# Two modulation panels per pair of the first norm with the pair multiplied at once, and three weight panels sharing the pairs behind every norm

## The diff under test

The first 16 modulation panels are taken as shift, scale, shift, scale and so on, through a ring of eight units in place of four. After each two of them the pair of blocks that they belong to is modulated, split and multiplied, while the next panels load; SyncE loads 12 units of the main weight among them. Behind all four norms three column panels share the pairs in place of two: the third takes two PSUM banks of the small jobs (4 and 5). The pairs of units that ride are placed by lists of granules (`RIDES`) in place of equal steps from granule 2, and two FFN modulation panels ride in the shared part in place of one. Cut to its core:

```diff
 ADA_PANELS = 6 * D // 256
-ADA_ALONE = 16
-RIDE, RIDING, RIDE_FIRST = (5, 7), (24, 16), (16, 72)
+ADA_START = 16
+RIDE_FIRST = (16, 72)
+RIDES = [[26 + k * 220 // 47 for k in range(48)], [26 + k * 216 // 31 for k in range(32)]]
 FFN_RIDING, FFN_FIRST = (32, 8), (40, 88)
 
 
-SHARED = [(panel, k) for k in range(6) for panel in range(2)] + [(panel, k) for panel in range(2) for k in (6, 7)]
+SHARED = [(panel, k) for k in range(6) for panel in range(3)] + [(panel, k) for panel in range(3) for k in (6, 7)]
 PLAIN = [(panel, k) for panel in range(2) for k in range(8)]
...
+        def ada_slot(slot):
+            return (RAWA, RAWB, RAWC, RAWC)[slot // 2][:, slot % 2 + (2 if slot >= 6 else 0)]
...
-                sp.dma_start(tile, unit_of(w_ada, i * step + a)).then_inc(ada_loaded[slot], 16)
+                sp.dma_start(ada_slot(slot), unit_of(w_ada, i * step + a)).then_inc(ada_loaded[slot], 16)
 
             sp.wait_ge(c_in, 16)
-            for u in range(4):
-                sp.dma_start(RAW[:, u], unit_of(w_ada, u)).then_inc(raw_loaded[u], 16)
-            with sp.Fori(1, ADA_ALONE) as i:
-                for u in range(4):
-                    sp.wait_ge(ada_used, i * 4 + (u - 3))
-                    sp.dma_start(RAW[:, u], unit_of(w_ada, i * 4 + u)).then_inc(raw_loaded[u], 16)
+            u = 0
+            for j in range(8):
+                for a in range(8 * j, 8 * j + 8):
+                    ada(a % 8, a, after=a - 7 if j else None)
+                while u < (2, 4, 5, 7, 8, 10, 11, 12)[j]:
+                    main(u)
+                    u += 1
             for l in range(DEPTH):
                 m, a = l * UNITS, 4 * RIDE_FIRST[l]
-                for u in range(4):
-                    if l == 0:
-                        sp.wait_ge(ada_used, 4 * ADA_ALONE - 3 + u)
-                    main(m + u)
-
-                def panels(n, i=0):
-
-
-                    step, u = 4 * RIDE[l], m + 4
-                    for j in range(4):
-                        for k in range(RIDE[l]):
-                            main(u, i, step)
-                            u += 1
-                            if k in (0, RIDE[l] // 2 + (1 - l)):
-                                for v in range(2):
-                                    unit = n + 4 * j + v + (2 if k else 0)
-                                    new = l == 0 and isinstance(i, int) and unit < a + 2
-                                    ada(v, unit, i, 16, None if new else unit if unit == a else unit - 1)
-
-                if l == 0:
-                    panels(a)
-                    with sp.Fori(1, RIDING[l] // 4) as i:
-                        panels(a, i)
-                else:
-                    with sp.Fori(0, RIDING[l] // 4) as i:
-                        panels(a, i)
-                for u in range(4 + RIDING[l] * RIDE[l], 127):
-                    main(m + u)
+                if l:
+                    for u in range(4):
+                        main(m + u)
+                rides = RIDES[l]
+                k = 0
+                for u in range(4 if l else 12, 128):
+                    while k < len(rides) and (u == 127 or (rides[k - 1] + 1 if k else rides[0] - 6) < 2 * u - 11):
+                        for v in range(2):
+                            ada(v, a + 2 * k + v, after=a + 2 * k + (v - 1 if k else 0 if l else v - 6))
+                        k += 1
...
                 ps = PS[:, 2 * pr:2 * pr + 2]
-                if kind == "lx":
+                if kind == "lx" and i == 2:
+                    ps = PS[:, 4:6]
+                    A(XE[:, 4:6, 3:259], ps[:, :, SP], ACT.Copy).then_inc(pair_free[pr], 1)
+                    for j in range(2):
+                        A(XE[:, 4 + j:5 + j, 259:347].rearrange("p j (b k) -> p j b k", k=11)[:, :, :, 3:11],
+                          ps[:, j:j + 1, SS].rearrange("p j (b k) -> p j b k", k=TS), ACT.Copy).then_inc(freed(f"lx{j}", l), 1)
+                    signal(xe_ready)
...
+            def modulated_hi(l, n, sc, sh, i):
+
+
+                act.wait_ge(hn_f32, l * 32 + 16 * n + 2 * i + 2)
+                s = i % 3 * 2
+                for j in range(2):
+                    c = 2 * i + j
+                    A(NT[:, s + j, SP], NT[:, s + j, SP], ACT.Identity, scale=MOD[:, sc + c, 0:1], bias=MOD[:, sh + c, 0:1])
+                drain()
+                A(HH[:, 2 * i:2 * i + 2], NT[:, s:s + 2], ACT.Copy).then_inc(hn_hi, 1)
...
                 A(SQ[:, 4 * k:4 * k + 4], X[:, 4 * k:4 * k + 4], ACT.Square).then_inc(sq_ready, 1)
-            for k in range(ADA_ALONE):
-                ada_rows(k)
-                if k == ADA_ALONE // 2:
-                    root("ss1", 0)
-            his(0, 0, 0, LOOK)
+            root("ss1", 0)
+            ahead[0] = 0
+            for j in range(8):
+                ada_rows(2 * j)
+                ada_rows(2 * j + 1)
+                modulated_hi(0, 0, SC1, SH1, j)
+                upto(0, 3 * j)
 
             for l in range(DEPTH):
-                ahead[0] = LOOK
-                hn_his(l, 0, SC1, SH1)
+                if l:
+                    ahead[0] = LOOK
+                    for i in range(8):
+                        modulated_hi(l, 0, SC1, SH1, i)
+                        if i >= 2:
+                            upto(l, 3 * i - 3)
 
...
-                hn_his(l, 1, SC2, SH2)
+                for i in range(8):
+                    modulated_hi(l, 1, SC2, SH2, i)
+                    if i == 3:
+                        ada_rows(FFN_FIRST[l])
+                    if i >= 2:
+                        his(l, 0, G_FFN + 3 * i - 2, 3)
...
-                layer, panel = n // ADA_PANELS, n % ADA_PANELS
+                layer, panel = n // ADA_PANELS, n % ADA_PANELS if n >= ADA_START else n % 2 * 8 + n // 2
...
+            def modulate(l, n, sc, sh, i):
+
+
+                c, nt = 2 * i, NT[:, i % 3 * 2:i % 3 * 2 + 2]
+                V.tensor_tensor(nt, X[:, c:c + 2], RS[:].unsqueeze(1).broadcast_to([P, 2, T]), ALU.mult)
+                drain()
+                nt = nt[:, :, SS].rearrange("p j (b k) -> p j b k", k=TS)
+                V.tensor_tensor(nt, nt, MOD[:, sc + c:sc + c + 2, 1:9].unsqueeze(3).broadcast_to([P, 2, NS, TS]), ALU.mult)
+                drain()
+                V.tensor_tensor(nt, nt, MOD[:, sh + c:sh + c + 2, 1:9].unsqueeze(3).broadcast_to([P, 2, NS, TS]), ALU.add)
+                signal(hn_f32, 2)
...
+            def modulated_lo(l, n, i):
+
+                dve.wait_ge(hn_hi, l * 16 + 8 * n + i + 1)
+                V.tensor_tensor(HL[:, 2 * i:2 * i + 2], NT[:, i % 3 * 2:i % 3 * 2 + 2], HHf[:, 2 * i:2 * i + 2],
+                                ALU.subtract).then_inc(hn_ready, 2)
...
             dve.wait_ge(x_in, 64)
-            for k in range(ADA_ALONE):
-                ada_sum(ADA_T2, k)
-                if k == ADA_ALONE // 2:
-                    rms(0, "ss1", 0)
-            los(0, 0, 0, LOOK)
+            rms(0, "ss1", 0)
+            ahead[0] = 0
+            for j in range(8):
+                ada_sum(ADA_T2, 2 * j)
+                ada_sum(ADA_T2, 2 * j + 1)
+                scale_by(0, SC1 + 2 * j, C_N1 + 2 * j, 2)
+                drain()
+                modulate(0, 0, SC1, SH1, j)
+                modulated_lo(0, 0, j)
+                upto(0, 3 * j)
+            drain()
 
             for l in range(DEPTH):
                 par = PAR[:, l, :]
                 if l:
+                    scale_by(l, SC1, C_N1)
                     rms(l, "ss1", 2 * l)
-                scale_by(l, SC1, C_N1)
-                drain()
-                ahead[0] = LOOK
-                apply_norm(l, 0, SC1, SH1)
+                    ahead[0] = LOOK
+                    for i in range(8):
+                        modulate(l, 0, SC1, SH1, i)
+                        if i:
+                            modulated_lo(l, 0, i - 1)
+                        if i >= 2:
+                            upto(l, 3 * i - 3)
...
                 for c in range(4):
-                    op = mm(PS[32 * c:32 * c + 32, 7, 0:256], CACT[:, 4 * u + c, :], tile[:, slot, c, :], u == 0, u == 3)
...
-                    granule(l, 0, g, q % 2, (c, c + 1), HH, HL, k == 0, k == n - 1, widths)
-                    if 0 < g <= 2 * RIDE[l] * RIDING[l] and g % (2 * RIDE[l]) == 0:
-                        ada_turn(ADA_T, RIDE_FIRST[l] + g // (2 * RIDE[l]) - 1)
-                    if g < 2 * RIDE[l] * RIDING[l] and g % RIDE[l] == 2:
-                        ada_pair(l, g // RIDE[l])
+                    granule(l, 0, g, 2 if (kind, i) == ("lx", 2) else q % 2, (c, c + 1), HH, HL, k == 0, k == n - 1, widths)
+                    if g - 2 in RIDES[l][1::2]:
+                        ada_turn(ADA_T, RIDE_FIRST[l] + RIDES[l].index(g - 2) // 2)
+                    if g in RIDES[l]:
+                        ada_pair(l, RIDES[l].index(g))
...
-            for k in range(ADA_ALONE):
+            mean_square("ss1", 0, 0, 0)
+            for n in range(ADA_START):
```

(203 more changed lines are left out.)

6 lines of the change are left out of this document (1 added, 5 removed).

## The computation

```python
c_act = jax.nn.silu(c)
for l in range(DEPTH):                                   # DEPTH = 2, D = 2048
    mod = c_act @ w_ada[l] + b_ada[l]                    # 2048 x 12288
    sh1, sc1, g1, sh2, sc2, g2 = jnp.split(mod, 6, axis=-1)
    hn = _rmsnorm(x, norm1_g[l]) * (1 + sc1[:, None]) + sh1[:, None]
    m, ... = _token_mixers(hn, ...)                      # z = hn @ w_in; GLA, RG-LRU, retention; mixed @ w_out
    x = x + g1[:, None] * m
    hn = _rmsnorm(x, norm2_g[l]) * (1 + sc2[:, None]) + sh2[:, None]
    f, ... = _conv_ffn(hn, ...)                          # up 2048 x 11264, width-3 conv, silu gate, down
    x = x + g2[:, None] * f
y = _rmsnorm(x, final_g)
```

## The kernel as it stood

| | us or share |
|---|---|
| median of 3 runs | 3562.56 |
| profiled execution, own time | 3568.93 |
| its span | 3567.1 |
| TensorE busy | 3389.0 (95%) |
| VectorE busy | 1951.0 (55%) |
| ScalarE busy | 1440.9 (40%) |
| TensorE's share of the chain that ended last | 85% |
| mean granted TensorE clock | 0.969 |

### Profiler output for the unedited kernel

How to read it: one execution, slowest core, us unless ns; L and a number is a source line. 1 busy time by engine, 2 the same in 40 slices (tenths; PEclk the granted TensorE clock), 3 DMA queues, 4 the chain that set the end, 5 groups by cost and what they waited for, 6 DMA issues and landing times.

```text
span 3567.1 us, 65990 instructions
## 1 busy us (share of the span) xinstructions
PE 3389.0 (95%) x23940; PEld 3140.8 (88%) x23940; DVE 1951.0 (55%) x3891; ACT 1440.9 (40%) x2486; POOL 36.2 (1%) x72
## 2 busy tenths in 40 slices
PE   5799999998999999999998999999899999999997
PEld 2478888887999999999996898987889999999997
DVE  0354454546665466545656544556666646665665
ACT  1343343434443344433435434444444434443442
POOL 1000000000000000000000000000000000000000
PEclk9799998999999999999999999999999999999999
DMA  8755554554555555555554555444455544444443
GB/s 298 254 184 208 193 188 158 174 175 160 194 201 205 206 206 212 206 206 205 201 194 142 182 187 174 163 154 146 156 183 205 176 149 148 151 148 147 152 152 112
DMA packets 175533, 647.06 MB, mean 181 GB/s; under 512 B 19792, under 2 KB 19920, under 8 KB 175120
## 3 DMA queue, kind: packets, MB, share of 16 engines
q1 hardware_dynamic: 168192, 612.44, 48.7%
q0 software_dynamic: 7184, 32.44, 2.6%
HBM read 630.31 MB, written 14.49 MB: 181 GB/s over the span
## 4 chain that ended last, share of the span: by engine, by line
PE 85%; DMA 4%; DVE 3%; ACT 3%; issue 2%; DVEq 1%; ACTq 1%; SPq 0%; POOL 0%; POOLq 0%
PE PS L1286 83%; DMA RAW<-in_w_ada 2%; DMA RAWA<-in_w_ada 2%; PE PS L1290 2%; DVE WLO L835 1%; ACT WHI L523 1%; DVEq L825 1%; DMA KD<-in_k_kd 0%; ACTq L510 0%; DVE ST L1174 0%; PE PS L1396 0%; ACT NT L622 0%; DVEq L828 0%; DVE NT L907 0%; ACTq L514 0%
## 5 line engine op out<-in xcount | busy, mean ns | idle before, releaser
L835 DVE TENSOR_TENSOR WLO<-RAW,WHI 128x512 fp32r<-128x512 f32 x1568 | 1058.7, 690 | 1204.2 <-ACT WHI L523 1173.2
L523 ACT ACTIVATE WHI<-RAW 128x512 fp32r<-128x512 f32 x1568 | 981.9, 631 | 1681.8 <-PE PS L1286 1669.7
L1286 PE MATMUL PS<-HH,WHI 128*128 128x320 f32 (+2 forms) x4864 | 1553.4, 319 | 58.5 <-DVE HL L902 32.9
L1286 PE MATMUL PS<-HL,WHI 128*128 128x320 f32 (+2 forms) x4864 | 1520.3, 313 | 0.0
L1286 PE MATMUL PS<-HH,WLO 128*128 128x320 f32 (+2 forms) x4864 | 1520.1, 313 | 0.0
L1286 PEld LDWEIGHTS PS<-HH,WHI 128*128 128x128 f32 (+2 forms) x4864 | 923.1, 190 | 118.3 <-issue 82.1
L1286 PEld LDWEIGHTS PS<-HL,WHI 128*128 128x128 f32 (+2 forms) x4864 | 923.7, 190 | 0.0
L1286 PEld LDWEIGHTS PS<-HH,WLO 128*128 128x128 f32 (+2 forms) x4864 | 922.6, 190 | 0.0
L1286 PE MATMUL PS<-MH,WHI 128*128 128x320 f32 x1408 | 437.1, 310 | 4.8 <-DVE ML L1223 4.8
L1286 PE MATMUL PS<-ML,WHI 128*128 128x320 f32 x1408 | 434.9, 309 | 0.0
L1286 PE MATMUL PS<-MH,WLO 128*128 128x320 f32 x1408 | 434.8, 309 | 0.0
(11 more groups left out here) (233 smaller groups left out, 1899.2 us busy)
## 6 DMA issues: line engine op xcount, KB each, us to landing
RAW<-in_w_main SPq DMA_DIRECT2D x784, 512.0 KB, 3.3
RAWA<-in_w_ada SPq DMA_DIRECT2D x240, 512.0 KB, 4.8
RAWB<-in_w_ada SPq DMA_DIRECT2D x80, 512.0 KB, 4.1
RAW<-in_w_ada SPq DMA_DIRECT2D x64, 512.0 KB, 5.1
out_gla<-ST POOLq DMA_DIRECT2D x8, 648.0 KB, 4.1
out_ret<-RST POOLq DMA_DIRECT2D x8, 576.0 KB, 5.1
ST<-in_st_gla POOLq DMA_DIRECT2D x8, 576.0 KB, 5.2
RST<-in_st_ret POOLq DMA_DIRECT2D x8, 512.0 KB, 6.2
```

Of the source, the lines that this page charges most:

```text
L523: A(WHI[:, g % 4], RAW[:, s, half:half + 2, :], ACT.Copy).then_inc(hi_ready, 1)
L835: V.tensor_tensor(WLO[:, g % 4], RAW[:, s, half:half + 2, :], WHI[:, g % 4].bitcast(f32), ALU.subtract).then_inc(split_ready, 1)
L1286: return nc.tensor.matmul(out, w, x, start=start, stop=stop)
```

## Timing with the edit

The kernel now needs 0.83% less time.

| | before | after |
|---|---|---|
| median, 7 runs each | 3563.97 us | 3532.83 us |
| lowest to highest | 3560.32 to 3572.66 | 3529.3 to 3548.54 |
| profiled execution, own time | 3568.93 | 3531.50 |
| its span | 3567.1 | 3529.7 |

The ratio is 0.9917, 95% interval 0.9898 to 0.9937: 31 us by the medians; the two traced executions happen to lie 37 us apart.

What follows compares the result with a forecast made beforehand. The prediction took the start to be bound by transfers and TensorE to be the limit later. It summed 3562.6 - 23 (start) - 9 (other norms) to about 3530 us, range 3512 to 3549.

Steps and rivals of the forecast that it cites:

- 23 at the start: Start of the kernel, first norm: the amount taken off 3562.6 us there, within 21 to 28 us.
- 9 at the other three norms: Behind the other three norms: a third panel per pair wins 9 us of TensorE's 18.8 us waits for HL.
- the 21 that its steps give: Start: 24 granules done at 171 us in place of 192 us net, a gain of 21 us.
- the 28 that it allowed for a deeper ring: Start: gain up to 28 us if the deeper ring fills the transfer holes.
- Its 198 us for 24 granules in the kernel before: Start, kernel before: 17 granules by 185 us, seven more in 12.6 us, so 24 at about 198 us.
- The limit of the start: Start: bound by transfers, so 12 more weight units, 6.3 MB at about 310 GB/s, cost 20 us.
- The interleaved granules: Start: most of the 18 granules placed among the modulation panels hide under the transfers.
- the 152 us that the prediction had added up: Start, changed kernel: loading with 12 more weight units, 20 us longer, ends near 152 us.
- The prediction's way to slower: 80 ridden pairs each wait 0.7 us more for RAWA: 56 us lost against 32 won, 3587 us; slower 0.05.

## Review

### Why the prediction held in its number, and where its reasons failed

The prediction was 3530 us, 32 us won: 23 at the start, 9 at the other three norms. Measured were 3532.83 us and 31 us. The 23 lies between the 21 that its steps give and the 28 that it allowed for a deeper ring; no step gives 23 itself. Its 198 us for 24 granules in the kernel before leaves out the gate products that run among them; counted, they were done at 205 us.

**Main cause.** Most of the gain is the ring of eight slots for the units of `w_ada`, which the prediction named only in half a sentence, for at most 7 us. Put alone into the kernel before, it gave 3539.8 us, a ratio of 0.9934, which is 24 us; by the medians of that session it is 29. With a ring of four put back into the changed kernel the time was 3557.3 us, a ratio of 0.9990, against 0.9917 with eight. With a ring of four and the panels alone at the start, third panels and ride lists kept, the ratio was 0.9997; with a ring of eight in that kernel it was 0.9928. Where the 37th granule begins, the deeper ring is ahead by 20, 21 and 23 us in the traces of these three pairs. Put alone into the kernel before, it is ahead by 35 us at the end of its trace, but these further 15 us come later, in work that is the same. That the main units no longer share slots with `w_ada` is not the cause: the two kernels with the ring put back keep that, and win nothing.

**The limit of the start was taken from the wrong row.** The step was: the start is bound by transfers at about 310 GB/s, so 12 more units cost 20 us. But 302 GB/s was what a ring of four let through. A 512 KB unit took a median of 5.1 us to land there, so four always in flight would give, as an estimate, 4 x 0.524 MB / 5.1 us, about 410 GB/s. They were not always in flight: between a landing and the next issue into the slot lay the strips of TensorE (the matmuls that use the unit), for which SyncE, from 20 to 135 us in the kernel before, waited 81 us in all:

```profile
SPq L381 <- PE PS L1286: 81.0, 56, 16.2
```

While the mean square ran in the middle of the panels the transfers stood nearly still for 6 us. With eight slots and the panels alone, 409 GB/s held from 60 to 100 us, and the first product behind the norm began at 123.3 us instead of 141.5. The Trainium skill, "Perfetto Trace Analysis", section Roofline, puts the ceiling of a single active core at its 16 DMA engines, about 435 GB/s; the 408 and 409 GB/s seen here lie just below it.

**The interleaved granules were said to hide under transfers; almost nothing of that was won.** With the panels alone at the start, 24 granules were done at 171 us; interleaved, at 168. The panels end at 154 us, near the 152 us that the prediction had added up, yet what holds the start is a chain: ScalarE copies the next panel to SBUF (to ROWS, from where TensorE turns it back) only behind the scaling of the pair and three splits, TensorE waits up to 4.1 us in a round, 32.1 us in all, and the transfers fall to nothing with all eight slots full. That the chain was the limit is shown by placing a pair's granules one panel later, one character of the program: waits for ROWS of 9.3 us, 24 granules at 144.5 us, 3512.98 us in all. The interleaving as written is 9 us by the medians (3541.89 against 3532.83), 4 us by the ratios, with overlapping intervals, and 3 us at the start by the traces. They part by 5 us more only from granule 141 to 180, where both run the same program, so the traces show 3 us for the interleaving itself; with a ring of four in both kernels they show 5.5.

**The three other norms were under-sized.** Of 18.8 us of waits for HL the prediction counted 9 as won. From 400 us on 2.1 us of such waits are left, and 3.8 us for WLO have come up. Two panels again behind the second norm of both layers bring 14.9 us of waits for HL back from 840 us on, and 3545.72 us; the ratio, 0.9943 against 0.9917, makes it 9 us for two norms, with overlapping intervals. The traces show it at the place: over the first 32 granules behind these two norms the changed kernel gains 5.0 and 4.3 us on the kernel before, and with two panels there 0.0 and 0.3. Over the first 36 granules of the second layer it gains 10.0 us, 3.2 of them three pairs only put off. So the three norms won about 16 us.

**Part of what was feared came.** The prediction's way to slower was that each of the 80 ridden pairs waits 0.7 us more for its units of `w_ada` (in the tile RAWA), 56 us in all. From granule 28 to granule 140 (215 to 515 us before, 178 to 495 after) these waits of TensorE rose from 5.9 us before,

```profile
PE PS L1286 <- DMA RAWA<-in_w_ada: 5.9, 8, 1.5
```

to 13.6 us after:

```profile
PE PS L1315 <- DMA RAWA<-in_w_ada: 13.6, 12, 4.0
```

That is 8 us given back, not 56, and about as much as the lead loses from granule 36 (29 us) to granule 140 (20 us). It goes with the new places of the pairs. All six kernels with the new lists, whatever their start and ring, waited 13.4 to 16.5 us for RAWA in granules 37 to 140 and took 285 to 296 us for them. The kernel before took 275.5 us; with only its ring deepened, and the pairs at the old equal steps, it took 273.5 us and waited 5.9:

```profile
PE PS L1283 <- DMA RAWA<-in_w_ada: 5.9, 8, 1.5
```

One pair more (1.07 us) rides there with the new lists, but no run changes the lists alone. These 9 to 21 us are why third panels and lists together, without the ring, won nothing. From granule 140 to granule 256 the lead grows to 30 us again; the clock from 515 to 680 us was 0.92 before and 0.96 in the same work after, but no run isolates this.

So the sum came out by luck, as errors met twice: the ring's gain was left out where the interleaving's was put in, and what the norms won beyond the 9 us, some 7, was about what the new places of the pairs cost.

### What to carry to other kernels

Before a rate is used as a limit, ask whether the requests in flight set it: the size of one transfer times the slots, divided by its time to land, against the rate seen. A rate well below that means that slots stood empty between a landing and the next issue. When work is interleaved into a loop, look at the order of every engine's queue, and not only at the data: here a 0.4 us copy behind 3.5 us of other work of ScalarE held TensorE and the transfers. A change with several parts is judged by putting each alone into the kernel before, the smallest one too.

### What the runs showed of the hardware

In the changed kernel TensorE's granted clock fell where it had gaps: in one round it was 0.59 of full speed from 95 to 100 us, where TensorE waited 4.1 us for the copy of a panel, and the granules after the wait began at the lower of its two levels, 1.2 GHz: matmuls are 0.27 us apart until 102.6 us, then 0.15.

```profile
99.37 0.47 PE L1315 MATMUL PS<-HH,WLO 128*128 128x320 f32 x1
99.64 0.47 PE L1315 MATMUL PS<-HH,WHI 128*128 128x320 f32 x1
...
102.80 0.30 PE L1315 MATMUL PS<-HH,WHI 128*128 128x320 f32 x1
102.94 0.31 PE L1315 MATMUL PS<-HL,WHI 128*128 128x320 f32 x1
```

This wait so cost more than its length, by an estimate 1.6 us (13 matmuls at 0.27 in place of 0.15 us). With a pair's granules one panel later, and these waits gone, the clock was 1.00 from 60 to 100 us, against 0.82 in the changed kernel:

```profile
60.00:100.00 40.00, 26.70 (x229) 22.27 (x226) 12.14 (x26) 11.73 (x23) 0.00 (x0) 0.82 0.80 308
```

The stretch then holds 387 matmuls in place of 229, though that count has the shorter waits in it too.

The granted clock of a row is not always TensorE's pace. In the kernel before it reads 1.00 from 20 to 80 us and 0.50 from 90 to 100 us, yet eight matmuls of a modulation panel take 1.08 us in both stretches, against 0.64 us at 117.3 us:

```profile
31.66 1.08 PE L1286 MATMUL PS<-RAW,CACT 128*32 128x256 f32 x8 [0.24 <-DMA RAW<-in_w_ada]
...
90.67 1.08 PE L1286 MATMUL PS<-RAW,CACT 128*32 128x256 f32 x8 [0.69 <-DMA RAW<-in_w_ada]
...
117.28 0.64 PE L1286 MATMUL PS<-RAW,CACT 128*32 128x256 f32 x8 [0.16 <-DMA RAW<-in_w_ada]
```
